# Key and value loads of the attention issued by GpSimd in place of SyncE, in a two-layer hybrid decoder trunk

**Profiler page.** One profiled execution on the slowest core, in us unless ns is written; L12 is line 12 of the kernel. 1 busy time (PEld: TensorE's weight loads), 2 busy tenths in 40 slices (PEclk: granted clock), 3 DMA queues, 4 the chain that ended last, 5 costly groups with the idle time before them and its releaser, 6 DMA issues.

```text
span 5075.7 us, 98672 instructions; the slowest of 8 cores (5038.5 to 5075.7 us)
## 1 busy us (share of the span) xinstructions
PE 4891.3 (96%) x33617; PEld 2693.4 (53%) x33617; DVE 2643.1 (52%) x4506; ACT 2541.6 (50%) x3831; POOL 956.4 (19%) x1188
## 2 busy tenths in 40 slices
PE   7997999899999999999999999999999999999989
PEld 3464445445545455555555555555554555556545
DVE  4456654465555654557545655555445464444324
ACT  2237412373533653447544555763546584566681
POOL 1213211211221211121111111121112131121130
PEclk9998999999999999999999999999999999999989
DMA  8889989988999986799666766567765567577744
GB/s 190 187 260 217 232 220 235 244 234 234 237 195 254 208 255 198 199 246 279 184 203 199 229 217 193 176 191 226 240 205 158 184 217 204 146 232 233 209 134 155
DMA packets 401717, 1072.99 MB, mean 211 GB/s; under 512 B 44784, under 2 KB 64496, under 8 KB 401232
## 3 DMA queue, kind: packets, MB, share of 16 engines
q1 hardware_dynamic: 367536, 954.77, 61.7%
q0 software_dynamic: 33696, 111.92, 14.0%
HBM read 1015.59 MB, written 162.82 MB: 232 GB/s over the span
## 4 chain that ended last, share of the span: by engine, by line
PE 85%; DMA 7%; DVE 3%; ACT 2%; issue 2%; SPq 1%; POOL 1%; DVEq 0%; ACTq 0%; POOLq 0%
PE ps L1731 84%; DMA sb_w<-wf 1%; ACT sb_b L1737 1%; DMA sb_w<-wts 1%; DMA sb_w<-wstr 1%; DVE sb_b L1746 1%; DMA sb_f<-hpark 1%; DMA sb_kst<-kcache 1%; DMA wstr<-sb_w 1%; DMA sb_f<-x 1%; SPq L1764 1%; DVE sb_f L1752 1%; DMA wf<-sb_w 0%; ACT sb_f L1737 0%; DVE sb_b L1752 0%
## 5 line engine op out<-in xcount | busy, mean ns | idle before, releaser
L1731 PE MATMUL ps<-sb_b,sb_w 128*128 128x512 bf16 (+1 forms) x23424 | 4303.2, 341 | 70.0 <-DMA sb_w<-wf 20.6
L1731 PEld LDWEIGHTS ps<-sb_b,sb_w 128*128 128x128 f16 x23424 | 2252.3, 98 | 1949.7 <-issue 239.7
L1737 ACT ACTIVATE sb_f<-ps 128x512 f32<-128x512 f32 x740 | 439.8, 597 | 1209.2 <-PE ps L1731 1175.2
L1737 ACT ACTIVATE sb_b<-ps 128x1024 bf16<-128x1024 f32 (+3 forms) x915 | 796.3, 927 | 340.5 <-PE ps L1731 339.9
L1752 DVE SCALAR_TENSOR_TENSOR sb_f<-sb_f,ps 128x512 f32<-128x512 f32 x704 | 481.6, 684 | 671.6 <-ACT sb_f L1737 669.9
L1752 DVE SCALAR_TENSOR_TENSOR sb_f<-ps,sb_f 128x512 f32<-128x512 f32 (+2 forms) x752 | 417.2, 585 | 773.9 <-PE ps L1731 756.6
L1746 DVE TENSOR_TENSOR sb_b<-sb_f,ps 128x512 bf16<-128x512 f32 x704 | 484.2, 688 | 414.3 <-PE ps L1731 385.8
L1737 ACT ACTIVATE sb_f<-sb_f 128x512 f32<-128x512 f32 (+1 forms) x607 | 366.8, 624 | 409.9 <-DVE sb_f L1752 233.6
L1746 POOL TENSOR_TENSOR sb_f<-sb_f 128x512 f32<-128x512 f32 x276 | 367.2, 1331 | 1084.1 <-ACT sb_f L1737 1047.8
L1746 POOL TENSOR_TENSOR sb_f<-sb_f,sb_cf 128x128 f32<-128x128 f32 x384 | 176.4, 474 | 907.1 <-DVE sb_f L1752 898.5
L1752 DVE SCALAR_TENSOR_TENSOR sb_b<-sb_f,sb_vecs 128x512 bf16<-128x512 f32 (+1 forms) x392 | 285.2, 768 | 73.7 <-ACT sb_f L1737 57.9
(11 more groups left out here) (77 smaller groups left out, 1734.8 us busy)
## 6 DMA issues: line engine op xcount, KB each, us to landing
sb_w<-wf SPq DMA_DIRECT2D x716, 512.0 KB, 6.0
sb_w<-wstr SPq DMA_DIRECT2D x784, 352.0 KB, 5.2
sb_w<-wts POOLq DMA_DIRECT2D x168, 512.0 KB, 11.2
wf<-sb_w SPq DMA_DIRECT2D x113, 512.0 KB, 12.6
wstr<-sb_w SPq DMA_DIRECT2D x112, 352.0 KB, 6.2
hpark<-sb_f SPq DMA_DIRECT2D x128, 256.0 KB, 9.0
sb_f<-hpark SPq DMA_DIRECT2D x128, 256.0 KB, 7.4
sb_vst<-vcache SPq DMA_DIRECT2D x96, 260.0 KB, 4.4
```

What stands on the lines that cost most here:

```text
L1731: return Inst(self, r and r.matmul(out, lhsT, rhs, start=start, stop=stop, skip_group_check=True))
L1737: return Inst(self, self.real and self.real.activation(*a, **k))
```

**Starting point.**

| what | before |
|---|---|
| time, median of 3 runs | 5094.1 us |
| the profiled execution's own time | 5077.28 us |
| its span (first to last instruction, slowest core) | 5075.7 us |
| TensorE busy | 4891.3 us (96%) |
| VectorE busy | 2643.1 us (52%) |
| ScalarE busy | 2541.6 us (50%) |
| GpSimd busy | 956.4 us (19%) |
| granted TensorE clock, mean of the slowest core | 0.986 |
| SyncE's queue waiting for TensorE | 2912.4 us in 1268 waits |
| SyncE's queue waiting for casting weight loads | 279.9 us in 47 waits |
| GpSimd idle until values landed | 674.2 us in 56 waits |

**Reference program.**

```python
def forgetting_attention(q, k, v, f_logit, b_f, q_g, k_g):
    q = rmsnorm(q.reshape(B, S, MIX_HEADS, HEAD_DIM), q_g).transpose(0, 2, 1, 3)
    k = rmsnorm(k.reshape(B, S, MIX_HEADS, HEAD_DIM), k_g).transpose(0, 2, 1, 3)
    v = v.reshape(B, S, MIX_HEADS, HEAD_DIM).transpose(0, 2, 1, 3)
    cum = jnp.cumsum(jax.nn.log_sigmoid(f_logit + b_f), axis=1).transpose(0, 2, 1)
    ...
        s = einsum('bhqd,bhkd->bhqk', qb, k) * scale + cb[..., None] - cum[:, :, None, :]
        s = where(key_pos <= q_pos, s, -inf)
        return einsum('bhqk,bhkd->bhqd', softmax(s), v)

for i in range(DEPTH):                      # DEPTH 2, D_MODEL 1024, SEQ 4096, D_FF 2816
    h = h + 0.5 * swiglu(rmsnorm(h), ffn1_w_in[i], ffn1_w_out[i])
    hn = rmsnorm(h)
    tok = rg_lru_mixer(hn) if i % 2 == 0 else forgetting_attention(...)   # 12 heads of 64
    h = h + concatenate([tok, memory_cross_attention(...)]) @ mix_w_out[i]
    h = h + 0.5 * swiglu(rmsnorm(h), ffn2_w_in[i], ffn2_w_out[i])
```

**Patch.** The step `kvload` moves from the SyncE walk to the GpSimd walk. Its waits, its two DMAs and its place in the list of steps are the same; the final waits for the two groups of semaphores move with it.

```diff
     def gpsimd(self, e):
...
+        def kvload(s, c, j, n, k, v, kthere, vthere):
+            for key in tuple(k[1]) + tuple(kthere):
+                e.wait_ge(*at(key))
+            ev[s, "k"] = e.dma_start(m.kst[k[0]][:, 0:n * 128], m.kc_d[c, :, j * 1024:j * 1024 + n * 128]).then_inc(
+                self.keys_in[k[0]], 16)
+            for key in tuple(v[1]) + tuple(vthere):
+                e.wait_ge(*at(key))
+            ev[s, "v"] = e.dma_start(m.vst[v[0]][:, 0:n], m.vc_d[c, :, 8 * j:8 * j + n, :]).then_inc(
+                self.values_in[v[0]], 16)
+
...
         self.walk({"constants": constants, "load_x": load_x, "load": load, "square_add": square_add, "conv": conv,
-                   "scan": scan, "vscale": vscale, "diag": diag})
-        for sem in [self.consts[2], self.consts[3]] + self.weight_cast:
+                   "scan": scan, "kvload": kvload, "vscale": vscale, "diag": diag})
+        for sem in [self.consts[2], self.consts[3]] + self.weight_cast + self.keys_in + self.values_in:
...
     def sync(self, e):
...
-        def kvload(s, c, j, n, k, v, kthere, vthere):
-            ...
-
...
-                   "kstore": kstore, "vstore": vstore, "kvload": kvload, "rows": rows, "columns": columns, "park": park,
+                   "kstore": kstore, "vstore": vstore, "rows": rows, "columns": columns, "park": park,
```

More of the change, by code:

```diff
@@ L2642, in sync @@
         self.walk({"constants": constants, "load_x": load_x, "load_mem": load_mem, "load": load, "wstore": wstore,
-                   "kstore": kstore, "vstore": vstore, "kvload": kvload, "rows": rows, "columns": columns, "park": park,
+                   "kstore": kstore, "vstore": vstore, "rows": rows, "columns": columns, "park": park,
                    "unpark": unpark, "store": store})
-        for group in (self.consts[0:2], self.page_in, self.page_out, self.weight_in, self.weight_out, self.keys_in,
-                      self.values_in, self.keys_out, self.values_out, [self.sums_out]):
+        for group in (self.consts[0:2], self.page_in, self.page_out, self.weight_in, self.weight_out, self.keys_out,
+                      self.values_out, [self.sums_out]):
             for sem in group:
```

**Predicted.** TensorE, busy 4,891 of 5,076 us, was taken to bound the kernel. From 5094 us, -6 for waits that vanish and +12 for later issues gave 5100 us, range 5065 to 5150.

**Effect.** Slower: a run takes 0.67% more time than it did.

| what | before | after |
|---|---|---|
| time, median | 5089.77 us | 5114.18 us |
| ratio to before, 95% interval | 1 | 1.0067 [1.0044, 1.0089] |
| span, mean of 8 cores of the profiled execution | 5058.2 us | 5094.9 us |
| TensorE idle until loaded keys landed, mean of 8 cores (range) | 3.0 us (0 to 7.9) | 29.9 us (26.3 to 34.8) |
| TensorE idle until GpSimd had scaled values, mean of 8 cores | 0 | 3.7 us |

The kernel is slower by 0.67%, some 34 us by the ratio and 24 us by the medians.

What follows compares the result with a forecast made beforehand.

Steps and rivals of the forecast that it cites:

- Step 1: Layer 1 attention: TensorE's 7.9 us of idle time ended by key loads is the most earlier issue can give directly.
- Step 2: Attention's last 100 us: GpSimd issue adds 1 to 2 us in about 14 rounds, half on path: about +12 us.
- Step 3: GpSimd pays 0.55 us for each of 240 issues, 132 us; busy only 19%, most falls into its idle time.
- Step 4: Key loads behind GpSimd's waits for ScalarE, 5 us late in 30 of 120 chunks: 5,244 us or more; chance 0.06.
- Slower landings: Loads issued by GpSimd may land slower: its weight loads take 11.2 us, SyncE's key loads 5.4; part of +12 us.

**Why the prediction was right on the class and short on the size.**

The prediction said: no change by the bound of 2%, 5100 us in a range of 5065 to 5150, a net loss of 6 us made of +12 for later issues in the last 100 us of the attention and -6 for waits that vanish. Measured were 5114.18 us against 5089.77, a ratio of 1.0067 [1.0044, 1.0089]. The direction and the range held; the net 6 us of the sum was a quarter or less of the loss of 24 to 34 us, and the range of 85 us was wide enough to hide that.

**The main cause.** The loads became late and slow for TensorE, which then stands without keys: its idle time ended by key loads rose from 3.0 to 29.9 us (means of 8 cores), out of 32.1 us by which all its idle time rose and 36.7 us by which the span did. Somewhat less than half of the loss is the place in GpSimd's line. With the loads left on SyncE and its hardware queue, but held to GpSimd's order in both directions, the kernel was 0.26% slower than before and key waits were 15.1 us; on the same chip the change was 0.68% slower. In mean spans, over the dies whose cores all had a granted clock of 0.982 or more, that is 16.0 us against 35.9. The other 20 us came only with the software queue: with GpSimd issuing and SyncE held to the old order as well, the span was 33.9 us longer than before, so the loss stayed although the order was the same as in the kernel on SyncE. Moving the keys alone gave 27.4 us and 20.6 us of key waits; moving the values alone gave 14.0 us, with key waits of 1.1 us and 9.4 us of waits for scaled values.

**Step 1, that TensorE's direct waits for keys bound the gain at 7.9 us: held.** On the eight cores they were 0 to 7.9 us, 3.0 in the mean. The sum still credited 6 us for vanished waits, near the bound of the slowest core and twice the mean, and the change won none of it; the values moved alone brought these waits down by 1.9 us.

**Step 2, that a later issue costs about 12 us: the term that was mis-sized.** It was priced as 1 to 2 us in each of 14 even rounds at the end, half of it exposed, which gives 7 to 14 us (the trace before has 12 value loads scaled between 4840 and 4925 us on its core 2, so 6 to 12). What happened was not even and not only there. A core has 9 to 12 waits for keys, most of a few us, one of 4.1 to 7.3 us near 2150 us, and one of 7 to 14 us where a pair of heads ends and a key load stands behind eight mask additions of 3.65 us together. In the kernel before it left 3.50 us ahead of those additions, after the change 3.58 us after their start. The attention of the last tile grew by 13.5 us, about the forecast, but by fewer and longer stops; the earlier stretches grew by 23 us together, and the sum had nothing for them, since GpSimd's idle time was to absorb the issues there. The slack should have been read where the engine's compute is ordered ahead of a load, not from a round without mask additions.

**Step 3, that GpSimd is busy only 19% and so has room: true and of no use.** It is busy 21% after. What decides is what stands ahead of the load in its line at the moment when the buffer is free, and idle time spent in waits is no room.

**Step 4, the way in which it could have become slower by over 2%, key loads 5 us late in 30 of the 120 chunks: the right mechanism at the wrong price.** Late loads behind GpSimd's own compute did come, mostly behind mask additions and scaling and not, as feared, behind sums of squares (of the 12 waits on core 2, two of 0.9 and 0.5 us), and TensorE waited about 10 times on a core and not 30. It should have stood in the sum at a smaller price and not outside it.

**Slower landings.** As feared for all loads, not seen: the median over the whole kernel was 5.1 us for keys after against 5.4 before. In the same order the difference is small too: in the last 150 us of the attention the median landing (mean over the cores) was 3.7 us from SyncE and 3.9 from GpSimd with SyncE held. But where three loads leave together, the first landed in 6.4 to 13.3 us with the change, in 3.3 to 4.6 us on SyncE in the same order. The longest stop of core 2 in the change run again (10.66 us) shows what the DMA engines did there (time, busy time of TensorE, its weight loads, VectorE, ScalarE and GpSimd, granted clock, DMA share, GB/s): ahead of the stop, in it, behind it.

```profile
4843.00:4848.60 5.60, 3.89 (x102) 3.34 (x102) 4.81 (x14) 3.75 (x8) 4.28 (x9) 1.00 0.96 196
4848.60:4857.80 9.20, 0.00 (x0) 0.02 (x1) 0.17 (x1) 1.01 (x4) 1.66 (x4) 0.62 0.99 142
4857.80:4863.00 5.20, 4.21 (x28) 1.70 (x28) 0.00 (x0) 4.38 (x5) 0.00 (x0) 0.69 0.76 293
```

The DMA engines are busy 99% of the stop at 142 GB/s. SyncE, no longer waiting at these loads, had sent two loads of decay rows and began four stores of the output within a microsecond of them; with SyncE held, no core had a landing above 8.1 us in the last 150 us of the attention. The Trainium skill, DMA: Bandwidth & Descriptors, section SWDGE vs HWDGE vs iDMA, says that the transfers of GpSimd and of SyncE feed different queues inside each DMA engine, and that the engine takes turns between them; the long landings beside SyncE's transfers are in line with it, though no run here shows the turns themselves. The window also shows a second price: the granted clock was 1.00 ahead of the stop and 0.69 behind it, where TensorE worked again after 9 us of idleness, so part of that stretch ran at the lower level of 1.2 GHz. The mean granted clock of the eight cores was 0.986 before and 0.984 after.

**What stays open.** Which property of the software queue costs the other 20 us was not taken apart: the issue of 0.54 to 0.58 us against 0.32 to 0.43 on SyncE, the landing of the first of three loads (median 4.5 us against 3.4 in the same order), or GpSimd's time, 132 us more, which delays its scaling. Holding SyncE cut key waits by 6 us and gave no time back: waits for weight loads and for scaled values rose by 7.4 us together and TensorE's idle time stayed (194.3 us against 193.7). That the weight loads wait because SyncE, which issues most of them, was itself held fits this and was not tested.

**What to carry to other kernels.**

A prefetch belongs on a queue whose engine has nothing to compute. An engine that is 80% idle is no free place for it: ask what stands ahead of each load in its line at the moment when the buffer comes free, and what its own compute behind the load will then wait for. To tell order from the way of the transfer, leave the loads where they are and add only the wait that the new order would impose; the two parts are then measured apart. And an engine relieved of waits runs ahead: look at what it now sends in the same microsecond as the load that is needed next.

**What the runs showed of the hardware.**

- The issue of a key load took GpSimd 0.54 to 0.62 us. SyncE took 0.32 to 0.43 us in the places shown, and a median of 0.42 in the kernel before, but up to 2.6 us for single ones. Three loads of 772 KB in all, left within 1.1 us, landed after 3.4 / 3.7 / 3.9 us from SyncE held to GpSimd's order in both directions (core 1), and after 3.8 / 4.1 / 4.2 us from GpSimd with SyncE held on the same core; on cores 2 and 4 of that kernel they took 6.4 to 7.2 us. The Trainium skill, DMA: Bandwidth & Descriptors, section Specifications, puts the first byte at about 1 us on GpSimd's path and 0.6 on SyncE's. No trace here has the first byte; the landings, which hold the whole transfer, differ in the same direction, by 0.3 to 0.4 us on core 1 and by 2.7 to 2.9 us on core 2.
- The same page, section Issuing engine by pattern, gives simple loads to SyncE and says that this way is generally faster; by this kernel it is: in the same order, the loads cost 0.26% over the kernel before from SyncE, and the change 0.68% from GpSimd.
- Three loads from GpSimd with two loads and four stores of SyncE beside them kept the DMA engines 99% busy for 9.2 us at 142 GB/s; ahead of it they moved 196 GB/s and behind it 293.
- Fewer waits for one cause need not shorten a kernel: key waits of 1.1 us (values alone on GpSimd) went with a kernel 0.42% slower than the one with 3.0 us, as 9.4 us of waits for scaled values came in.
